# Sample attention moved ahead of the scan, the attention half of the output projection mixed into taps and SSM output, and the SSM output through DRAM in four blocks

**Trace summary.** The page is one execution under the profiler, slowest core; times in us unless marked ns, Lnnn a source line. Parts: engine busy times, 40 slices in busy tenths (PEclk is TensorE's granted clock), DMA queues, the critical chain, the costliest instruction groups (busy, mean ns, idle before and its releaser), DMA issues.

```text
span 915.8 us, 15142 instructions
## 1 busy us (share of the span) xinstructions
PE 773.0 (84%) x5066; PEld 495.1 (54%) x5067; DVE 317.1 (35%) x740; ACT 213.6 (23%) x445; POOL 159.8 (17%) x342
## 2 busy tenths in 40 slices
PE   5997787798979995499998888888999999999750
PEld 3554455647745464266664545554666666666430
DVE  3479659680205234312221211111222212222217
ACT  5000125510324122022221212211222222222113
POOL 2015001310002000322221112211222222222100
PEclk9999797995769996599998988999999999999985
DMA  9202017062492328489999999999999968999966
GB/s 352 70 1 92 30 40 99 2 132 107 101 382 82 151 118 323 186 356 417 418 420 417 420 418 420 418 421 417 420 391 404 374 261 328 417 418 417 419 247 251
DMA packets 59592, 255.37 MB, mean 279 GB/s; under 512 B 19850, under 2 KB 22794, under 8 KB 36368
## 3 DMA queue, kind: packets, MB, share of 16 engines
q1 hardware_dynamic: 52560, 242.86, 67.8%
q0 software_dynamic: 6240, 11.46, 3.4%
q10 hardware_dynamic: 768, 0.72, 0.2%
HBM read 241.38 MB, written 22.30 MB: 288 GB/s over the span
## 4 chain that ended last, share of the span: by engine, by line
PE 55%; DMA 15%; SPq 13%; DVE 11%; ACT 3%; issue 2%; POOLq 0%; POOL 0%; DVEq 0%; ACTq 0%
PE pair L940 15%; PE pair L962 9%; DMA slot<-in_w_exp_up 7%; PE pair L739 7%; PE pair L602 5%; SPq L329 4%; SPq L332 4%; DMA reg_f<-in_w_exp_up 4%; SPq L323 3%; PE pair L941 3%; DMA slot<-in_w_in_qkv 2%; PE pair L844 2%; PE pair L664 2%; PE pair L660 2%; PE pair L916 1%
## 5 line engine op out<-in xcount | busy, mean ns | idle before, releaser
L940 PE MATMUL pair<-slot,probs 128*64 128x256 f32 x800 | 185.2, 392 | 19.9 <-DMA slot<-in_w_exp_up 18.7
L941 PE MATMUL pair<-slot,probs 128*64 128x256 f32 x800 | 185.4, 392 | 0.0
L940 PEld LDWEIGHTS pair<-slot,probs 128*64 128x64 f32 x800 | 112.6, 142 | 72.9 <-issue 40.0
L941 PEld LDWEIGHTS pair<-slot,probs 128*64 128x64 f32 x800 | 112.5, 142 | 0.0
L1574 DVE TENSOR_TENSOR sums<-iota_t,sums 128x640 bf16<-128x640 f32 x38 | 32.0, 841 | 219.5 <-POOL sums L534 214.5
L940 PE MATMUL pair<-reg_h,probs 128*64 128x256 f32 x384 | 92.1, 402 | 12.9 <-DMA reg_f<-in_w_exp_up 12.8
L602 PE MATMUL pair<-reg_h,slot 128*128 128x512 f32 x160 | 86.4, 623 | 14.0 <-DVEq L1241 11.5
L962 PE MATMUL pair<-slot,sums 128*64 128x512 f32 x400 | 91.3, 597 | 4.5 <-ACT sums L1152 4.5
L941 PE MATMUL pair<-reg_f,probs 128*64 128x256 f32 x384 | 92.2, 402 | 0.0
L1629 DVE TENSOR_TENSOR probs<-pair,probs 64x256 f32<-64x256 f32 x74 | 31.5, 426 | 140.1 <-ACT probs L1150 90.9
L940 PEld LDWEIGHTS pair<-reg_h,probs 128*64 128x64 f32 x384 | 55.5, 146 | 41.3 <-issue 25.9
(11 more groups left out here) (363 smaller groups left out, 1039.8 us busy)
## 6 DMA issues: line engine op xcount, KB each, us to landing
slot<-in_w_exp_gate SPq DMA_DIRECT2D x22, 2048.0 KB, 22.4
slot<-in_w_exp_up SPq DMA_DIRECT2D x22, 2048.0 KB, 27.1
slot<-in_w_exp_down SPq DMA_DIRECT2D x44, 1024.0 KB, 26.6
reg_h<-in_w_exp_gate SPq DMA_DIRECT2D x10, 2048.0 KB, 23.0
reg_f<-in_w_exp_up SPq DMA_DIRECT2D x10, 2048.0 KB, 27.8
reg_h<-in_w_exp_down SPq DMA_DIRECT2D x10, 512.0 KB, 20.2
reg_f<-in_w_exp_down SPq DMA_DIRECT2D x10, 512.0 KB, 21.0
probs_t<-in_w_exp_down SPq DMA_DIRECT2D x10, 512.0 KB, 22.1
```

The lines of the kernel that those rows point to most:

```text
L940: pe.matmul(gu[j][0:TT], lhs, gate_w[q][:, h, c, out], start=n == 0, stop=n == KD - 1)
L941: ins = pe.matmul(gu[j][TT:P], lhs, up_w[q][:, h, c, out], start=n == 0, stop=n == KD - 1)
```

**Timings so far.**

| what | value |
|---|---|
| time, median of 3 executions | 912.12 us (908.37 to 916.93) |
| the profiled execution, its own time | 918.72 us |
| its span in the profile | 915.8 us |
| PE / PEld busy | 773.0 us (84%) / 495.1 us (54%) |
| DVE / ACT / POOL busy | 317.1 us (35%) / 213.6 us (23%) / 159.8 us (17%) |
| moved by DMA | 255.37 MB, mean 279 GB/s |
| the chain that ended last | PE 55%, DMA 15%, SyncE's queue 13%, DVE 11% |

**Task.**

```python
hp, hs = _rmsnorm(xp, g_norm_mix[l]), _rmsnorm(xs, g_norm_mix[l])
qp, kp, vp, up = _project(hp, w_in[l]); qs, kq, vq, us = _project(hs, w_in[l])
ap = _attn_prompt(qp, kp, vp, attn_sinks[l])                       # window 128 + own chunk, sinks
a_s, k_roll, v_roll = _attn_sample(qs, kq, vq, cache_k[l], cache_v[l], attn_sinks[l])
sp, hr_p, hi_p = _ssm(up, h0, h0, disc, ...)                       # h_t = a h_(t-1) + B u_t
ss, hr_s, hi_s = _ssm(us, state_ssm_re[l], state_ssm_im[l], disc, ...)
# in _ssm: y = Re(C h) + D u; y = gelu(y); y = y * sigmoid(y @ w_glu + b_glu)
mix_p = concatenate([_rmsnorm(ap, g_attn_out[l]), _rmsnorm(sp, g_ssm_out[l])], -1) @ w_out[l]
mix_s = concatenate([_rmsnorm(a_s, g_attn_out[l]), _rmsnorm(ss, g_ssm_out[l])], -1) @ w_out[l]
xp, xs = xp + mix_p, xs + mix_s
f = _hier_moe(rmsnorm rows, router, w_exp_gate, w_exp_up, w_exp_down)   # top 1 of 4 groups, top 2 of 8
y = _rmsnorm(x + f, g_final)
```

**Change tried.** VectorE computes the rotations of the scan between attention units and not ahead of them, and the two output tables later in the loop; the projections of the SSM input stand at units 0, 2 and 4, and the transposes of the step table at unit 6. Sample attention follows prompt attention at once; chunk sums, taps, scan and SSM output come behind it. The output projection of one row tile is split into single matmuls (`out_step`): step 0 goes into sample attention, steps 1 and 2 go one matmul at a time between the taps, steps 3 and 4 between the matmuls of the last three quarters of the SSM output. Each quarter of the SSM output is stored to DRAM and loaded again by itself, GELU follows by quarters, and the first GLU column group takes the quarters as they come. Loads of the residual, the router weights and the two gains are issued earlier.

```diff
-OP_PAIR = (0, 1, 2, 0, 2, 1, 2, 1, 2, 1)
+OP_PAIR = (2, 0, 1, 0, 1, 1, 2, 1, 2, 1)
...
             sp.wait_ge(s["kv_out"], 3)
+            for b in range(NB):
+                sp.dma_start(v_new[:, b, :], kv_row[LS * b:LS * b + LS, NT - 1, P:256]).then_inc(s["vnew_in"], 16)
             for n, name in enumerate(("k", "v")):
                 sp.dma_start(o[f"new_{name}_prompt"], kv_row[:, NT - 2, P * n:P * n + P])\
                     .then_inc(s["cache_out"], 16)
...
+            rows_of = lambda x: x.rearrange("(i p) n -> p i n", p=P)
+            sp.wait_ge(s["sc_ps"], 16)
+            sp.wait_ge(s["streams_ready"], 1)
+            sp.dma_start(resid[:, 0:2], rows_of(a["x_rows"])[:, 0:2]).then_inc(s["in_resid"], 16)
+            sp.wait_ge(s["av_ps"], NT)
+            sp.dma_start(resid[:, 2:NT], rows_of(a["x_rows"])[:, 2:NT]).then_inc(s["in_resid_b"], 16)
+            sp.dma_start(w_r, a["w_router"].rearrange("(p k) n -> p k n", k=KD)).then_inc(s["in_rows"], 16)
+            sp.dma_start(g_ffn[:], a["g_norm_ffn"].to_broadcast((P, D))).then_inc(s["in_rows"], 16)
+            sp.dma_start(g_fin[:], a["g_final"].to_broadcast((P, D))).then_inc(s["in_rows"], 16)
+
             sp.wait_ge(s["conv_zero"], 1)
             sp.wait_ge(s["kern_done"], 1)
             for t in range(T):
                 sp.dma_start(conv_w[GC * t:GC * t + GC, :, GC * t:P], kern[0:GC, :, 0:P - GC * t])\
                     .then_inc(s["conv_in"], 16)

-            rows_of = lambda x: x.rearrange("(i p) n -> p i n", p=P)
-            sp.wait_ge(s["sc_ps"], 16)
-            sp.wait_ge(s["streams_ready"], 1)
-            sp.dma_start(resid[:, 0:2], rows_of(a["x_rows"])[:, 0:2]).then_inc(s["in_resid"], 16)
             sp.wait_ge(s["conv_in"], 16 * T)
             sp.dma_start(w_ssm, a["w_out"][:, GB:KD]).then_inc(s["out_w"], 16)
             sp.wait_ge(s["states_done"], 3)
             sp.dma_start(w_glu, a["w_glu"].rearrange("(k p) n -> p k n", p=P)).then_inc(s["out_w"], 16)

-            for b in range(NB):
-                sp.dma_start(v_new[:, b, :], kv_row[LS * b:LS * b + LS, NT - 1, P:256]).then_inc(s["vnew_in"], 16)
-
-            sp.wait_ge(s["y_out_done"], 8)
-            ys = y_scr.rearrange("(g c) t n -> t c g n", c=GC)
-            for t in range(T):
-                sp.dma_start(ys[t], u_c[GC * t:GC * t + GC]).then_inc(s["y_stored"], 16)
-            sp.wait_ge(s["y_stored"], 16 * T)
-            sp.dma_start(y_t, y_scr.rearrange("(b p) t n -> p b (t n)", p=P)).then_inc(s["y_in"], 16)
+            ys = y_scr.rearrange("(b g c) t n -> b t c g n", b=GB, c=GC)
+            for b in range(GB):
+                sp.wait_ge(s["y_out_done"], 2 * b + 2)
+                for t in range(T):
+                    sp.dma_start(ys[b, t], u_c[GC * t:GC * t + GC, 8 * b:8 * b + 8]).then_inc(s["y_stored"], 16)
+                sp.wait_ge(s["y_stored"], 16 * T * (b + 1))
+                sp.dma_start(y_t[:, b], y_scr[P * b:P * b + P].rearrange("p t n -> p (t n)")).then_inc(s["y_in"], 16)
             sp.dma_start(o["state_prompt"], h_last[:]).then_inc(s["states_out"], 16)
             sp.dma_start(o["state_sample"], h_dec[:]).then_inc(s["states_out"], 16)
...
             hf_rows = hf_scr.rearrange("(i p h) n -> i p (h n)", p=P, h=2)
-            sp.wait_ge(s["av_ps"], NT)
-            sp.dma_start(resid[:, 2:NT], rows_of(a["x_rows"])[:, 2:NT]).then_inc(s["in_resid"], 16)
-            sp.dma_start(w_r, a["w_router"].rearrange("(p k) n -> p k n", k=KD)).then_inc(s["in_rows"], 16)
-            sp.dma_start(g_ffn[:], a["g_norm_ffn"].to_broadcast((P, D))).then_inc(s["in_rows"], 16)
-            sp.dma_start(g_fin[:], a["g_final"].to_broadcast((P, D))).then_inc(s["in_rows"], 16)
-
             sp.wait_ge(s["glu_ps"], GB)
             sp.dma_start(slot[1][:, 8192:10240].rearrange("p (k n) -> p k n", k=2), down_v[1, :, 0])\
                 .then_inc(down_in[1], 16)
...
-            def kernels(q):
+            def kernels(q, fill):

                 if q >= 1:
                     pe.wait_ge(s["kern_out"], 2 * q)
...
-            def ssm_out(q):
+                    fill(j)
+
+            def ssm_out(q, fill):

                 if q >= 1:
...
                                             states[rows, r, i, :], start=False, stop=i == 1)
                             if j == 3 and i == 1:
                                 ins.then_inc(s["y_ps"], 1)
+                    fill(j)
...
-            def out_project(t, n):
+            def out_step(t, n, k):

                 i, m = t % NT, t // NT
                 left = (attn_t, mix_t)[m]
-                if n == 0 and t >= 2:
+                if n == 0 and k == 0:
                     earlier = [u + 1 for u in range(t) if OP_PAIR[u] == OP_PAIR[t]]
                     if earlier:
                         pe.wait_ge(s["op_out"], earlier[-1])
+                ins = pe.matmul(pp[OP_PAIR[t]][:, n, :], left[:, k, P * i:P * i + P],
+                                (w_att, w_ssm)[m][:, k, 512 * n:512 * n + 512], start=k == 0, stop=k == GB - 1)
+                if n == 1 and k == GB - 1:
+                    ins.then_inc(s["op_ps"], 1)
+
+            def out_project(t, n):
+
                 for k in range(GB):
-                    ins = pe.matmul(pp[OP_PAIR[t]][:, n, :], left[:, k, P * i:P * i + P],
-                                    (w_att, w_ssm)[m][:, k, 512 * n:512 * n + 512], start=k == 0, stop=k == GB - 1)
-                if n == 1:
-                    ins.then_inc(s["op_ps"], 1)
+                    out_step(t, n, k)
...
             scores(1)
             for n in range(8):
-                if n < 3:
-                    project(7 + n)
-                elif n == 3:
+                if n in (0, 2, 4):
+                    project(7 + n // 2)
+                elif n == 6:
                     for q in range(4):
                         turn_bp(q)
-                elif n == 4:
-                    pe.wait_ge(s["bp_out"], 8)
-                    pe.wait_ge(s["u_in"], 16 * T)
-                    for h in range(8):
-                        chunk_sums(h)
-                elif n < 7:
-                    if n == 5:
-                        pe.wait_ge(s["out_tab_done"], 1)
-                        pe.wait_ge(s["sum_out"], 8)
-                    for q in range(2):
-                        kernels(2 * (n - 5) + q)
                 if n + 2 < 8:
                     scores(n + 2)
                 turn_probs(n)
...
             squares(3)

-            pe.wait_ge(s["in_w_att"], 16)
-            pe.wait_ge(s["attn_done"], 2)
-            pe.wait_ge(s["sc_read"], 8)
-            pe.wait_ge(s["pt_out"], 8)
-            for t in range(2):
-                for n in range(2):
-                    out_project(t, n)
-            pe.wait_ge(s["conv_in"], 16 * T)
-            pe.wait_ge(s["kern_out"], 8)
-            pe.wait_ge(s["states_done"], 3)
-            for q in range(4):
-                ssm_out(q)
...
             pe.wait_ge(s["streams_ready"], 1)
             pe.wait_ge(s["in_attn"], 32)
-            pe.wait_ge(s["op_out"], 2)
+            pe.wait_ge(s["sc_read"], 8)
             for j in range(3):
                 bs = range(3 * j, min(3 * j + 3, NB))
                 if j == 2:
-                    pe.wait_ge(s["y_out_done"], 8)
-                    out_project(2, 0)
+                    pe.wait_ge(s["in_w_att"], 16)
+                    pe.wait_ge(s["attn_done"], 1)
+                    pe.wait_ge(s["bp_out"], 8)
+                    out_project(0, 0)
                     pe.wait_ge(s["exp_done"], 9)
                 for b in bs:
...
                     ins = pe.transpose(pp[1][0:LS, 1, c:c + P], pr[:, b - 3 * j, WIN:NK], ident[:])
                 ins.then_inc(s["pt_ps"], 1)
                 if j == 1:
-                    out_project(2, 1)
+                    out_project(0, 1)
                 pe.wait_ge(s["pt_out"], n + 1)
                 if j == 0:
...
             ins.then_inc(s["av_ps"], 1)

-            pe.wait_ge(s["gelu_done"], 1)
-            pe.wait_ge(s["out_w"], 32)
+            pe.wait_ge(s["u_in"], 16 * T)
+            pe.wait_ge(s["op_out"], 1)
+            for h in range(8):
+                chunk_sums(h)
+            squares(NT - 1)
+            pe.wait_ge(s["out_tab_done"], 1)
+            pe.wait_ge(s["sum_out"], 8)
+            pe.wait_ge(s["attn_done"], 3)
             pe.wait_ge(s["exp_done"], 11)
             pe.wait_ge(s["pt_out"], 11)
+            for q in range(4):
+                kernels(q, lambda k: out_step(1 + q // 2, q % 2, k))
+
+            pe.wait_ge(s["conv_in"], 16 * T)
+            pe.wait_ge(s["kern_out"], 8)
+            pe.wait_ge(s["states_done"], 3)
+            pe.wait_ge(s["attn_done"], NT)
+            ssm_out(0, lambda k: None)
+            for q in range(1, 4):
+                ssm_out(q, lambda k: out_step(3 + q // 3, (q - 1) % 2, k))
+            out_project(4, 1)
+
+            pe.wait_ge(s["out_w"], 32)
             for n in range(GB):
-                if n == 1:
```

(108 more changed lines are left out.)

**After the run.** Change in run time: +3.0%.

The changed kernel takes 939.47 us (median of 10 executions, 935.24 to 944.72) against 913.16 us for the kernel before (10 executions beside it): a ratio of 1.0298, 95% interval 1.0262 to 1.0334. It is slower, by some 26 us. The profiled execution took 942.59 us, with a span of 939.7 us against 915.8.

The account below looks back on a forecast made before the run. No engine is full between 85 and 300 us; one dependency chain bounds the kernel. Its gains and additions sum to an SSM half of W_out 10 to 12 us later, hence 922 us, range 905 to 938 us.

Parts of the forecast that it names:

- the direction: Whole kernel: slower by over 1% at chance 0.5, within 1% at 0.3, faster by over 1% at 0.2.
- Rotations off the path: Ahead of the projection's second half: rotations leave VectorE's path, where TensorE idled 11.54 us.
- Sums and taps leave the loop: Attention loop: without chunk sums and taps another 6 or 7 us gained; prompt attention ends near 171 us instead of 189.
- Sums and taps as a bare stage: After sample attention: chunk sums and taps, with sixteen output-projection matmuls mixed in, run from 196 to about 221 us.
- The bare store: Behind the taps: store into the convolution matrix, some 20 us with GpSimd addition and landing, nothing but scan's end under it.
- The SSM output: Starts near 241 us against 203; 40 us allowed with mixed matmuls, halfway between full and half clock, against 33 before.
- The prediction's other side: Mixed matmuls hold full clock through taps and SSM output, attention gains more; SSM half near 291 us, kernel 902 us.
- What comes back: After the SSM output: only the last block's trip remains, about 12 us against 21; first GLU column group hides too.
- the remaining GLU: Behind the last block's trip: the three remaining GLU column groups end near 306 us.
- the bare wait behind it: After the GLU: about 6 us of bare wait for the last normalised block, covered by projection before.
- sample attention: Now directly after prompt attention: about 25 us on the chain, ending at 196 us; formerly hidden under the DRAM trip.
- the SSM half: SSM half of W_out in the output projection: starts near 312 us against 300, 10 to 12 us later.

**Why the prediction had the direction right and the size wrong.**

**The main cause.** Before, chunk sums, taps, GpSimd's advance of the sample states and the store of the taps into the block matrix ran inside or right behind the attention loop, where they added little to the time. The change put them behind sample attention, where they form a bare chain of 51.9 us (chunk sums at 201.86 us, SSM output at 253.71) that everything after waits for. Chunk sums and taps put back into the loop, with sample attention still first and the SSM output still mixed and in four blocks (the second and third steps of the output projection went in one piece behind sample attention, the V rows of the samples elsewhere, and projections, rotations and output tables one or two units earlier), gave 914.5 us and not 939.5: 25 us less by the medians, 23 by the ratios to the kernel before, of the 26 to 27 that the change costs. Its loop ends 1.3 us later than the changed one's, and its SSM output starts at 226.49 us, 27.2 us earlier. The kernel before, from the end of the loop at 189.29 us to the SSM half of the output projection at 303.74, needs 114.5 us; the changed one needs 146.9 us from 178.2 to 325.14, and comes out 21.4 us behind in spite of its earlier loop. The first expert matmul is 24.1 us late; the remaining 2.7 us go to the first steps of that half.

**Rotations off the path: right, 10 us.** The prediction took the rotations of the scan out of the wait of 11.54 us ahead of the projection. The projection starts 9.9 us earlier. The kernel before with only this move took 903.7 us against 910.9 us in the same session, ratio 0.994: at the end it is worth 6 to 7 us.

**Sums and taps leave the loop: the first step that failed, +3 to +7 us.** The prediction gave this another 6 or 7 us and ended prompt attention near 171 us. It ended at 178.2. From the start of the projection to the end of the loop it is 92.3 us before and 91.1 us after: 1.2 us for 14 to 16 us of TensorE's work. Other executions scatter: in the traces of five kernels with the changed loop it ended between 174.2 and 178.1 us, 88.9 to 91.4 us after the projection's start (to the first matmul behind it), and in three with sums and taps inside it took 91.7 to 92.2. So the loops without them are 0.3 to 3.3 us shorter, in no trace 6. TensorE waits for VectorE in their place. This row of TensorE's timeline after shows the longest such wait, behind three VectorE instructions of 2.3 us for an output table:

```profile
152.04 1.97 PE L704 MATMUL pair<-ident,slot 128*128 128x128 f32 x8 [9.31 <-DVE slot L1410]
```

The change itself put these tables there, two units later than before. The windows from 141 to 169 us show it, the kernel after first, then the kernel before with only the rotations moved, which holds sums and taps and has the tables earlier: VectorE is busy for 27.0 of 28 us in one and for 19.4 in the other, TensorE for 14.9 and 22.8.

```profile
141.00:169.00 28.00, 14.92 (x79) 9.75 (x80) 27.01 (x36) 12.66 (x33) 3.56 (x1) 0.67 0.78 125
```

```profile
141.00:169.00 28.00, 22.82 (x376) 16.99 (x376) 19.42 (x38) 16.33 (x48) 8.11 (x20) 0.89 0.06 20
```

So what the loop would have gained without sums and taps and with the tables in their old place is not shown; no run separates the two. The transposes in the row above also take 1.97 us, where the same eight take 1.09 us in the last 30 us of that other loop: the granted clock there is 1.00, and 0.61 in the changed kernel.

**Sums and taps as a bare stage: foreseen, mis-sized by +9 us.** The prediction had them, with sixteen matmuls of the output projection, in 25 us. They took 34.4 us (201.86 to 236.3). Two terms were small. First, a row of the kernel before that shows "x32" in 13.98 us is sixteen matmuls of the program, each in two instructions, so a matmul costs 0.87 us, and mixed between taps 1.05 us: the sixteen take 14 to 17 us, where the reading of one instruction each would give 7. The prediction does not divide its 25 us, so whether it read the row so is open. Second, chunk sums and taps alone take 19.7 us (202.15 to 221.89 with the matmuls taken out from between them), and in the new place they lie bare on the chain; 25 us leave 5 for the sixteen matmuls.

**A second strand that the prediction did not have.** With the sixteen matmuls moved behind the taps, the taps ended at 221.9 us, but the kernel took 941.7 us, no less. The store was held until GpSimd had advanced the sample states (234.2 us) and added the skip term. GpSimd's timeline after shows one kind of operation beside VectorE's two-input operations, beside its scan operation, and after the end of VectorE's scan stage at 230.6 us; the last row is the skip term's:

```profile
211.20 1.25 POOL L481 TENSOR_TENSOR reg_h<-tables,pw 128x128 f32<-128x128 f32 x1
...
218.01 2.27 POOL L482 TENSOR_TENSOR reg_h<-tables,pw 128x128 f32<-128x128 f32 x1
...
231.56 0.41 POOL L481 TENSOR_TENSOR reg_h<-reg_h,pw 128x128 f32<-128x128 f32 x1
...
236.37 1.05 POOL L493 TENSOR_TENSOR reg_h<-skip,ident 16x512 f32<-16x512 f32 x1 [2.86 <-ACT slot L1024]
```

The states take 24 us here and 9.6 us before, when VectorE was not in the scan. With the matmuls out from between the taps, either remedy for this strand gave 14 to 15 us by the medians, 11 by the ratios: the skip term added ahead of the states 927.5 us, the scan held back until the states were done 926.2 us. Some 10 us of it is the chain, 39 us from chunk sums to SSM output against 49.7; most of the rest is an SSM output whose clock rose sooner. So TensorE's taps with their matmuls (to 236.3 us) and GpSimd's states (to 233.5 us) were about equally long. Taking out TensorE's matmuls alone brought nothing; a faster GpSimd alone was not run, but in the changed kernel GpSimd idles only 2.86 us for the last taps (last row), so it could not have made the store start earlier while they lasted. In the changed kernel this strand ends just ahead of TensorE's, so the prediction's sum, which went along TensorE only, lost nothing by leaving it out; but it is why mending TensorE's part alone does not help.

**The bare store: right.** About 20 us were expected, with issues of 13.12 us in the rows; after, TensorE idles 17.4 us for it, 13.07 of them issues.

**The SSM output: right in length, in part by luck.** The prediction allowed 40 us, halfway between the clocks; it took 40.7 us. But the mixed matmuls did not raise the clock at first: it was 0.50 from 253.7 to 277 us and 1.00 from there. In four other kernels with the same mixing the stage took 38.4 to 43.7 us, as the clock rose sooner or later. With the matmuls taken out it was 0.50 to the end and the stage 37.9 us, and stage and GLU together 69.8 us against 65.6. The prediction's other side, full clock through taps and SSM output, came half true: the taps ran at 1.00 throughout.

**What comes back: about right.** The last quarter's trip to GELU took 8.9 us (294.4 to 303.3) where 12 were expected, the remaining GLU 16 us and not 13, and the bare wait behind it was 5.79 us where 6 were expected. The errors named here and above, +7.2 for the loop, +9.4 for sums and taps, +0.7 for the SSM output, -3.1 and +3.0 here, with -1.3 for sample attention (23.7 us) and -2.6 for the store, make up the 13 us by which the SSM half came later than forecast (325.1 against 312 us). The forecast also put the SSM half of the kernel before at 300 us, where the trace has 303.74, so that its own 312 us meant a delay of 8 us and not 12.

**What is still open.** With sums and taps back in the loop the kernel took 914.5 us, and the kernel before with only the rotations moved 903.7 us. The 10 to 11 us between them belong to sample attention put first, where it no longer covers the trip of `y` through DRAM, to the mixing and to the four blocks; these were not tried apart. Nor was the changed loop with the output tables in their old place.

**What to carry to other kernels.**

Work that stands in the waits of a loop can be nearly free there: here 14 to 16 us of it stood in loops only 0.3 to 3.3 us longer than those without it. Before taking it out, ask what the loop will wait for in its place, move no other engine's work into the same stretch, and price the work at its full length in the new place. A stage that becomes bare has to be summed along every engine that feeds its end: if two strands are about equally long, shortening one alone brings little. And a wait that keeps two engines apart can be worth more than the overlap it gives up, so look at the mean time of one operation in each place before calling two strands parallel.

**What the runs showed of the hardware.**

GpSimd's elementwise addition or product of 128x128 floats takes 0.41 to 0.46 us with VectorE out of the way, 1.25 to 1.47 us beside VectorE's two-input operations of 128x1024, and 2.27 to 2.32 us beside its scan operation, of which VectorE shows two in 4.73 us: about one VectorE instruction for each of GpSimd's. VectorE itself loses less, 1.31 to 1.48 us for most of these operations where 1.22 is usual; but beside GpSimd's addition of the skip term, with the scan held back, two of them took 1.96 and 2.28 us. The scan instruction in VectorE's timeline after:

```profile
217.70 4.73 DVE L1379 TENSOR_TENSOR_SCAN slot<-slot,reg_h 128x1024 f32<-128x1024 f32 x2
```

The Trainium skill, page "SBUF — State Buffer", section "Who interferes with whom", says that a VectorE instruction with two SBUF inputs contends with a GpSimd instruction that reads SBUF, since they share a port pair under an exclusive lock. These runs agree: one wait that kept the two engines apart brought the same GpSimd instructions from 24 back to 9.6 us.

The clock was also not what a busy TensorE suggests. In the changed kernel it stayed at 0.50 for 23 us of the SSM output, with TensorE busy for 22.5 of them and matmuls of 128x512 mixed in for the last 12, and then rose to 1.00; in the four other kernels with this mixing the stretch at 0.50 was 18 to 29 us. A long wait ahead of it is not needed for that: TensorE had waited 17.4 us in the changed kernel, but in the kernel before the clock fell from 1.00 to 0.51 some 5 us into the SSM output, with no wait longer than 0.84 us around it. Between the taps of the changed kernel the same kind of matmuls ran at 1.00 throughout. What sets the moment of the rise is not shown.
